# One addition and two fused passes for a unit's masks and maxima, and one lookup for both halves of an expert index, in an eight-core decoder trunk

## The chip, the cores and the metric

The kernel runs on all 8 cores of one Trainium2 chip. Each core computes 64 of the 512 tokens of the output. The metric is the device time of the slowest core in microseconds (us). The median of three runs of the kernel before is 1072.66 us (1069.92 to 1081.89).

## The reference, cut to what matters

The trunk has two layers: differential attention and then PEER experts, sliding-window attention and then PEER experts, each followed by a layer norm. Two parts of it matter here. In differential attention a softmax is taken over masked scores; in PEER every token and head looks up 16 of 16384 experts, by the best 16 sums of two lists of 16 keys.

```
s = jnp.einsum('bqhpd,bkhpd->bhpqk', qi, k) * scale
s = jnp.where((kpos[None, :] <= qpos[:, None])[None, None, None], s, -jnp.inf)
p = jax.nn.softmax(s, axis=-1)
a = p[:, :, 0] - lam * p[:, :, 1]
...
s1, i1 = lax.top_k(sc[:, :, 0], K)
s2, i2 = lax.top_k(sc[:, :, 1], K)
cand = (s1[..., :, None] + s2[..., None, :]).reshape(Tb, PK_HEADS, K * K)
cidx = (i1[..., :, None] * PK_N_KEYS + i2[..., None, :]).reshape(Tb, PK_HEADS, K * K)
top_s, pos = lax.top_k(cand, K)
eidx = jnp.take_along_axis(cidx, pos, axis=-1)
g = jax.nn.softmax(top_s, axis=-1)
u = u_emb[eidx]
hval = jax.nn.gelu(jnp.einsum('thkd,td->thk', u, xb), approximate=False)
return jnp.einsum('thk,thkd->td', g * hval, v_emb[eidx])
```

## The kernel before, in words

A core works on 256 token places in 8 blocks of 32: blocks 0 to 5 in layer 0 (128 places of window and the 64 own ones), blocks 6 and 7 in layer 1 (the own ones). A token has 8 heads in PEER. Four quarters of the 128 partitions hold two heads each, so that a block is 128 partitions wide with 2 x 16 = 32 expert steps (`hh` is 0 or 1, `k` runs from 0 to 31).

First the projections of the attention run for all 512 places on TensorE (`project`, `project_values`), while VectorE splits weights and rotates keys and queries (`split_low`, `rope`). Then comes the long part, 8 x 32 = 256 steps `(m, k)`, each with the same four parts on four engines:

- GpSimd issues a gather (L533): for each partition one row of 8 KB (an expert's u and v), 1 MB in all, into one of the 6 slots of `ring`. It waits until TensorE is done with the step that lies 6 before it, and at `k` = 0 and 16 for the 16 indices of the next half (`idx_ready`).
- VectorE multiplies the u half by the token and adds it up (`dot`, L1331), as soon as the slot has landed.
- ScalarE makes the expert's weight of it (`weigh`, L1067 and L1071).
- TensorE adds the weighted v half to the block's sums (`sum_experts`, L737).

All other work is hung between these steps by a plan, `plan(engine, m)`: a table that says behind which step of which block each engine does which stage. Each engine goes through its own list in order. Two kinds of stage are touched here.

- **Units.** The attention of a block has two units of four heads, 12 in all. TensorE writes a unit's scores to two banks of `cb` (2 x 384 or 2 x 512 columns), VectorE adds the masks and takes the maxima (`maxima`, L1361 to L1367), ScalarE takes the exponentials (`exps`, L963), and VectorE combines the two maps (`combine`). Units 0 to 3 lie before the steps, 4 to 11 in blocks 0 to 2. `maxima` adds the mask `pad` over all columns, adds the causal mask `after` over the last 128, reduces to the negated maximum and multiplies by the scale.
- **Routes.** A block's expert indices are made by `route(m, stage)` on VectorE in six parts for each `hh`: part 0 the top 16 of both lists of keys, part 1 the top 16 of their 256 sums, part 2 the ranks, part 3 and part 4 the lookup of the first and of the second half of the index (L1258 to L1262: compare, multiply, reduce, over 16 x 16 elements each; part 4 also writes `eidx`, L1265 and L1272), part 5 the gates. `route_plan` takes the step of each part. For block 1 the parts of `hh` = 0 lie behind steps 27, 28, 29, 29, 30 and 31 of block 0; for blocks 6 and 7 behind steps 25, 26, 27, 27, 28 and 28 of the block before; for blocks 2 to 5 they follow each other, one behind each step, from the middle of the block before or sooner. `route_first` does block 0's first half in two times eight experts, so that the first gather can start on eight.

## Time and profile before

| what | value |
|---|---|
| median of three runs | 1072.66 us |
| the profiled execution | 1078.8 us |
| its span on the slowest core (core 1) | 1077.0 us |
| spans of the eight cores | 1061.7 to 1077.0 us |
| VectorE busy (core 1) | 659.2 us, 61% |
| TensorE busy | 552.0 us, 51% |
| ScalarE busy | 431.4 us, 40% |
| GpSimd busy | 295.1 us, 27% |
| read from HBM | 311.19 MB |

All rows are of core 1. A busy time is the sum over an engine's instructions; a row of a timeline gives the start in us, the duration, the engine, the line, and in brackets how long the engine had been idle and what ended it. The DMA share is the mean busy share of the core's 16 DMA engines.

### The profile page before, as it was taken

How to read it: one execution, taken by the hardware profiler on the slowest of the kernel's cores; microseconds unless marked ns; L12 is line 12 of the kernel's file. 1: busy time of each engine (PE TensorE's matmuls, PEld its weight loads, DVE VectorE, ACT ScalarE, POOL GpSimd, SP SyncE). 2: the span in 40 equal slices, each digit the busy share in tenths (PEclk: the TensorE clock that was granted, in tenths of full speed). 3: DMA queues.
4: the chain of work that ended last, by engine and by line, in shares of the span. 5: the costliest groups of instructions: out<-in, count | busy, mean ns of one | idle time of the engine just before them, and what ended most of it. 6: DMA issues, size and time to landing. Idle time of an engine off the chain costs nothing.

```text
span 1077.0 us, 13675 instructions; the slowest of 8 cores (1061.7 to 1077.0 us)
## 1 busy us (share of the span) xinstructions
PE 552.0 (51%) x4994; PEld 267.0 (25%) x4994; DVE 659.2 (61%) x1597; ACT 431.4 (40%) x1019; POOL 295.1 (27%) x263
## 2 busy tenths in 40 slices
PE   4898963356335555446345113373566356733332
PEld 3786741112112112113112000030333023310000
DVE  3656236666687786886476125864665875678344
ACT  3665324354536536455325112152433343343222
POOL 0000002332323343233223114334423332233440
PEclk9899985567566666567566555565666666665555
DMA  6449602999699999999999999999999899889994
GB/s 186 145 133 291 205 30 78 314 334 330 232 305 338 301 337 332 321 343 303 340 327 341 318 335 337 340 335 331 341 335 310 309 324 344 280 293 324 339 340 200
DMA packets 45475, 312.34 MB, mean 290 GB/s; under 512 B 5464, under 2 KB 6360, under 8 KB 11488
## 3 DMA queue, kind: packets, MB, share of 16 engines
q0 software_dynamic: 36864, 268.45, 74.3%
q1 hardware_dynamic: 8544, 43.02, 12.9%
q8 instruction: 39, 0.64, 0.2%
q14 instruction: 28, 0.23, 0.1%
HBM read 311.19 MB, written 0.26 MB: 289 GB/s over the span
## 4 chain that ended last, share of the span: by engine, by line
DMA 34%; PE 25%; DVE 25%; ACT 11%; issue 4%; POOL 1%; SPq 0%; POOLq 0%; ACTq 0%; DVEq 0%
DMA ring<-in_pk_uv,ew_eidx 32%; DVE ring L1331 8%; PE accA L737 6%; DMA da_w<-in_da_w 3%; ACT ew_by_token L1099 2%; ACT ew_gelu L1067 2%; ACT ew_diag L1071 1%; PE accB L691 1%; PE cb L651 1%; PE cb L858 1%; DVE ew_stats L1411 1%; PE cb L869 1%; ACT L1067 1%; POOL ring L533 1%; ACT L963 1%
## 5 line engine op out<-in xcount | busy, mean ns | idle before, releaser
L533 POOL DMA_INDIRECT ring<-in_pk_uv,ew_eidx x256 | 294.3, 1149 | 757.9 <-PE accA L737 562.0
L737 PE MATMUL accA<-ring,ew_diag 128*32 128x256 f32 x2048 | 247.4, 574 | 463.9 <-ACT ew_diag L1071 460.4
L1331 DVE SCALAR_TENSOR_TENSOR ring<-ring,ew_xrep 128x1024 f32<-128x1024 f32 x256 | 310.0, 1223 | 212.8 <-DMA ring<-in_pk_uv,ew_eidx 211.0
L1067 ACT ACTIVATE ew_gelu<-sel,ew_h 128x32 f32<-128x32 f32 x256 | 81.8, 320 | 424.4 <-DVE ring L1331 420.1
L737 PEld LDWEIGHTS accA<-ring,ew_diag 128*32 128x32 f32 x2048 | 53.9, 134 | 628.0 <-ACT ew_diag L1071 578.4
L1071 ACT ACTIVATE ew_diag<-ew_gelu,ew_gates 128x32 f32<-128x32 f32 x256 | 82.3, 321 | 9.2
L1339 DVE TENSOR_TENSOR da_whl<-da_w,da_whl 128x1024 fp32r<-128x1024 f32 x24 | 29.3, 1221 | 20.5 <-ACT da_whl L937 20.5
L1099 ACT ACTIVATE ew_by_token<-cb 32x256 f32<-32x256 f32 x48 | 18.0, 375 | 44.5 <-PE cb L651 17.9
L937 ACT ACTIVATE da_whl<-da_w 128x1024 fp32r<-128x1024 f32 x24 | 25.3, 1059 | 25.3 <-DMA da_w<-in_da_w 25.0
L1067 ACT ACT_TABLE_LOAD x27 | 34.6, 1283 | 0.5
L691 PE MATMUL accB<-ew_wq,ew_xTb 128*32 128x256 f32 x384 | 32.6, 500 | 0.5 <-ACT ew_xTb L1021 0.5
L570 PE MATMUL accA<-da_xh,da_whl 128*128 128x512 f32 (+1 forms) x64 | 23.7, 370 | 17.4 <-DVE da_xl L1522 13.8
L651 PE MATMUL cb<-da_wo,da_oT 128*32 128x256 f32 x384 | 28.6, 461 | 0.4 <-ACT da_oT L1003 0.4
L1405 DVE SCALAR_TENSOR_TENSOR ew_xB<-ew_xB,ew_by_token 32x1024 f32<-32x1024 f32 x8 | 9.7, 1213 | 23.4 <-ACT ew_by_token L1099 23.4
L571 PE MATMUL accA<-da_xl,da_whl 128*128 128x512 f32 (+1 forms) x64 | 23.1, 361 | 0.0
L572 PE MATMUL accA<-da_xh,da_whl 128*128 128x512 f32 (+1 forms) x64 | 22.9, 358 | 0.0
L1213 DVE MAX8 ew_top<-ew_sc 128x8 f32<-128x128 f32 x32 | 7.8, 284 | 24.5 <-ACT ew_sc L1042 24.5
L570 PE MATMUL accB<-da_xh,da_whl 128*128 128x512 f32 (+1 forms) x64 | 21.4, 335 | 0.3 <-DVE da_whl L1339 0.3
L572 PE MATMUL accB<-da_xh,da_whl 128*128 128x512 f32 (+1 forms) x64 | 21.2, 332 | 0.0
L571 PE MATMUL accB<-da_xl,da_whl 128*128 128x512 f32 (+1 forms) x64 | 21.2, 332 | 0.0
L1331 DVE DVE_READ_ACCUMULATOR ring<-ring,ew_xrep 128x1 f32 x256 | 20.8, 81 | 0.0
L1361 DVE TENSOR_TENSOR cb<-cb,da_pad 128x1024 f32<-128x1024 f32 (+1 forms) x12 | 13.7, 1141 | 11.5 <-PE cb L611 11.5
(232 smaller groups left out, 998.1 us busy)
## 6 DMA issues: line engine op xcount, KB each, us to landing
da_w<-in_da_w SPq DMA_DIRECT2D x24, 512.0 KB, 4.9
ew_sw_w<-in_sw_w SPq DMA_DIRECT2D x1, 5120.0 KB, 24.8
da_wo<-in_da_w_o SPq DMA_DIRECT2D x4, 1024.0 KB, 9.8
ring<-in_pk_uv,ew_eidx POOLq DMA_INDIRECT x256
ew_wo<-in_sw_w_o SPq DMA_DIRECT2D x1, 4096.0 KB, 39.3
ew_wq<-in_pk_wq SPq DMA_DIRECT2D x1, 4096.0 KB, 45.8
ew_wq<-in_pk_wq SPq DMA_DIRECT2D x1, 3072.0 KB, 13.4
da_x_stage<-in_x_t SPq DMA_DIRECT2D x4, 512.0 KB, 9.7
```

The costliest lines, as they stand in the source:

```text
L533: pool.indirect_dma_start(out=ring[s % RING], out_offset=None, in_=a[f"pk_uv{int(m >= BLOCKS0)}"], in_offset=bass.IndirectOffsetOnAxis(ap= ...
L570: pe.matmul(part, whl[:, slot, 0, cols], xh[:, c, toks], start=(c == 0), stop=False)
L571: pe.matmul(part, whl[:, slot, 0, cols], xl[:, c, toks], start=False, stop=False)
L572: last = pe.matmul(part, whl[:, slot, 1, cols], xh[:, c, toks], start=False, stop=(c == C - 1))
L651: last = pe.matmul(bank[quad], oT0[:, c], wo[:, c, cols], start=(c == 0), stop=(c == HEADS - 1))
L691: last = pe.matmul(accB[quad, 1, 0:D // QUARTERS], xTb[:, c], wq[:, c, cols], start=(c == 0), stop=(c == C - 1))
L737: pe.matmul(accA[quad, m % 2, 0:D // QUARTERS], diag[:, s % 4], ring[s % RING][:, D:][:, cols], start=(k == 0), stop=(k == STEPS - 1)).the ...
L1067: act.activation(spread[:, s % 4], sel[:], ACT.Gelu, scale=h[:, m % 2, at]).then_inc(gelu_done, 1)
L1071: act.activation(diag[:, s % 4], spread[:, s % 4], ACT.Copy, scale=gates[:, m % 2].rearrange("p a b -> p (a b)")[:, at]).then_inc(diag_rea ...
L1099: last = act.activation(by_token[part, cols], bank[quad, 0:D // QUARTERS], ACT.Copy)
L1331: dve.scalar_tensor_tensor(out=u, in0=u, scalar=1.0, in1=xrep[:, b], op0=ALU.mult, op1=ALU.mult, accum_out=h[:, b, k:k + 1]).then_inc(dot_ ...
L1339: dve.tensor_tensor(whl[:, g % SLOTS, 1], w[:, g % W_RING], whl[:, g % SLOTS, 0].bitcast(F32), ALU.subtract).then_inc(wl_ready, 1)
```

## The change

`maxima` adds `after` first, and then makes one fused pass for each of the two maps: it adds `pad`, multiplies by the negated scale, writes that back, and takes the minimum on the way. ScalarE's exponential takes its scale as -1. The lookup of both halves is done over 2 x 16 x 16 elements at once, in the place of `scratch` that the top-16 passes have left; a route has five parts in place of six, so the plan's tables shrink by one entry.

```diff
+        equal = scratch[:, 0:2 * K * K].rearrange("p (a b c) -> p a b c", a=2, b=K)
...
-        ROUTE_PARTS = 6
+        ROUTE_PARTS = 5
...
-                parts.append(route_plan(engine, 1, [{0: 27, 1: 28, 2: 29, 3: 29, 4: 30, 5: 31}], 25))
+                parts.append(route_plan(engine, 1, [{0: 27, 1: 28, 2: 29, 3: 30, 4: 31}], 25))
...
-                parts.append(route_plan(engine, m + 1, [{0: 25, 1: 26, 2: 27, 3: 27, 4: 28, 5: 28}, {0: 29, 1: 30}], 23))
+                parts.append(route_plan(engine, m + 1, [{0: 25, 1: 26, 2: 27, 3: 27, 4: 28}, {0: 29, 1: 30}], 23))
...
             def exps(s):
...
-                act.wait_ge(nmax0_ready, s + 1)
+                act.wait_ge(nmax0_ready, 2 * (s + 1))
...
                     last = act.activation(E0[:, r, 0:L], cb[:, r, 0:L], ACT.Exp, bias=nmax0[:, s % 2, r:r + 1],
-                                          scale=SCALE, accum_out=rsum0[:, s % 2, r:r + 1])
+                                          scale=-1.0, accum_out=rsum0[:, s % 2, r:r + 1])
...
-                elif part < 5:
-
-                    eq, half = cand[:, hh], part - 3
-                    own.link(dve.tensor_tensor(eq, rank[:, half].unsqueeze(2).broadcast_to([P, K, K]),
-                                               iota_rank[:].unsqueeze(1).broadcast_to([P, K, K]), ALU.is_equal))
-                    own.link(dve.tensor_tensor(eq, eq, idf[:, half, hh].unsqueeze(1).broadcast_to([P, K, K]),
+                elif part == 3:
+
+                    own.link(dve.tensor_tensor(equal, rank[:].unsqueeze(3).broadcast_to([P, 2, K, K]),
+                                               iota_rank[:].unsqueeze(1).unsqueeze(1).broadcast_to([P, 2, K, K]),
+                                               ALU.is_equal))
+                    own.link(dve.tensor_tensor(equal, equal, idf[:, :, hh].unsqueeze(2).broadcast_to([P, 2, K, K]),
                                                ALU.mult))
-                    own.link(dve.tensor_reduce(eij[:, half], eq, AX.X, ALU.add))
-                    if half == 0:
-                        return
+                    own.link(dve.tensor_reduce(eij[:], equal, AX.X, ALU.add))
                     own.link(dve.scalar_tensor_tensor(out=eidf[:], in0=eij[:, 0], scalar=float(NK), in1=eij[:, 1],
                                                       op0=ALU.mult, op1=ALU.add))
...
                 dve.wait_ge(s0_done, s + 1)
-                own.link(dve.tensor_tensor(cb[:, 0:2, 0:L], cb[:, 0:2, 0:L],
-                                           pad[:, 0:L].unsqueeze(1).broadcast_to([P, 2, L]), ALU.add))
                 at = P - TB - (Q0 + b * TB - (L - P))
                 own.link(dve.tensor_tensor(cb[:, 0:2, L - P:L], cb[:, 0:2, L - P:L],
                                            after[:, at:at + P].unsqueeze(1).broadcast_to([P, 2, P]), ALU.add))
-                own.link(dve.tensor_reduce(nmax0[:, s % 2], cb[:, 0:2, 0:L], AX.X, ALU.max, negate=True))
-                dve.tensor_scalar(nmax0[:, s % 2], nmax0[:, s % 2], SCALE, None, ALU.mult).then_inc(nmax0_ready, 1)
+                for r in range(2):
+                    dve.tensor_tensor_reduce(out=cb[:, r, 0:L], in0=cb[:, r, 0:L], in1=pad[:, 0:L], scale=-SCALE,
+                                             scalar=-NEG, op0=ALU.add, op1=ALU.min,
+                                             accum_out=nmax0[:, s % 2, r:r + 1]).then_inc(nmax0_ready, 1)
```

`route_first` has the same lookup over 2 x 8 x 16 elements, twice: 3 passes in place of 6 before the first eight indices and again before the second eight. Blocks 6 and 7 have the parts of their second half (`hh` = 1) behind steps 2, 2 and 6 of their own block in place of 2, 2, 3 and 6.

On VectorE, at the end of block 5 (from the ranks of part 2 to the index of block 6), the order before is this; L1331 is the dot of step 28.

```order
L1254 CAST ew_rank<-ew_half_u 128x32
L1258 TENSOR_TENSOR ew_scratch<-ew_rank,iota_rank 128x256
L1260 TENSOR_TENSOR ew_scratch<-ew_scratch,ew_idf 128x256
L1262 TENSOR_REDUCE ew_eij<-ew_scratch 128x16
L1331 SCALAR_TENSOR_TENSOR ring,ew_h<-ring,ew_xrep 128x1024
L1258 TENSOR_TENSOR ew_scratch<-ew_rank,iota_rank 128x256
L1260 TENSOR_TENSOR ew_scratch<-ew_scratch,ew_idf 128x256
L1262 TENSOR_REDUCE ew_eij<-ew_scratch 128x16
L1265 SCALAR_TENSOR_TENSOR ew_eidf<-ew_eij 128x16
L1272 CAST ew_eidx<-ew_eidf 128x16
```

And at the same place of VectorE in the changed kernel, where the dot has line 1329:

```order
L1255 CAST ew_rank<-ew_half_u 128x32
L1258 TENSOR_TENSOR ew_scratch<-ew_rank,iota_rank 128x512
L1261 TENSOR_TENSOR ew_scratch<-ew_scratch,ew_idf 128x512
L1263 TENSOR_REDUCE ew_eij<-ew_scratch 128x32
L1264 SCALAR_TENSOR_TENSOR ew_eidf<-ew_eij 128x16
L1271 CAST ew_eidx<-ew_eidf 128x16
L1329 SCALAR_TENSOR_TENSOR ring,ew_h<-ring,ew_xrep 128x1024
```

The dot of step 28 has moved from the middle of the lookup to behind the index.

On VectorE in block 1, around the maxima of unit 6 and the second half's index of the same block, the order before is this.

```order
L1258 TENSOR_TENSOR ew_scratch<-ew_rank,iota_rank 128x256
L1260 TENSOR_TENSOR ew_scratch<-ew_scratch,ew_idf 128x256
L1262 TENSOR_REDUCE ew_eij<-ew_scratch 128x16
L1331 SCALAR_TENSOR_TENSOR ring,ew_h<-ring,ew_xrep 128x1024
L1361 TENSOR_TENSOR cb<-cb,da_pad 128x1024
L1364 TENSOR_TENSOR cb<-cb,da_after 128x2x128
L1366 TENSOR_REDUCE da_nmax<-cb 128x2
L1367 TENSOR_SCALAR da_nmax<-da_nmax 128x2
L1258 TENSOR_TENSOR ew_scratch<-ew_rank,iota_rank 128x256
L1260 TENSOR_TENSOR ew_scratch<-ew_scratch,ew_idf 128x256
L1262 TENSOR_REDUCE ew_eij<-ew_scratch 128x16
L1265 SCALAR_TENSOR_TENSOR ew_eidf<-ew_eij 128x16
```

And there in the changed kernel (ISA stands for the fused pass and for the reading of its minimum):

```order
L1258 TENSOR_TENSOR ew_scratch<-ew_rank,iota_rank 128x512
L1261 TENSOR_TENSOR ew_scratch<-ew_scratch,ew_idf 128x512
L1263 TENSOR_REDUCE ew_eij<-ew_scratch 128x32
L1264 SCALAR_TENSOR_TENSOR ew_eidf<-ew_eij 128x16
L1271 CAST ew_eidx<-ew_eidf 128x16
L1329 SCALAR_TENSOR_TENSOR ring,ew_h<-ring,ew_xrep 128x1024
L1360 TENSOR_TENSOR cb<-cb,da_after 128x2x128
L1363 ISA cb,da_nmax<-cb,da_pad 128x512
L1363 ISA da_nmax 128x1
L1363 ISA cb,da_nmax<-cb,da_pad 128x512
L1363 ISA da_nmax 128x1
```

The whole lookup now stands before the dot and the maxima; before, its second half stood behind them.

## Rows read from the trace of the kernel before

**Rows 1.** The page, part 2 (the span in 40 slices) and part 3 (queues).
```profile
DMA  6449602999699999999999999999999899889994
GB/s 186 145 133 291 205 30 78 314 334 330 232 305 338 301 337 332 321 343 303 340 327 341 318 335 337 340 335 331 341 335 310 309 324 344 280 293 324 339 340 200
...
q0 software_dynamic: 36864, 268.45, 74.3%
```

**Rows 2.** Windows: busy us (count) of PE, PEld, DVE, ACT, POOL; clock; DMA share; GB/s.
```profile
280.00:300.00 20.00, 5.50 (x38) 1.37 (x42) 13.21 (x48) 5.00 (x14) 6.35 (x6) 0.50 0.56 195
...
330.00:340.00 10.00, 9.55 (x116) 4.45 (x116) 7.63 (x13) 3.23 (x10) 4.91 (x4) 0.70 0.89 282
340.00:480.00 140.00, 71.72 (x836) 28.27 (x828) 110.64 (x303) 72.41 (x171) 47.48 (x44) 0.66 0.99 328
...
850.00:860.00 10.00, 3.12 (x24) 0.61 (x24) 9.53 (x40) 2.03 (x7) 4.30 (x4) 0.50 0.72 237
...
960.00:970.00 10.00, 3.25 (x24) 0.61 (x24) 9.49 (x41) 2.03 (x7) 4.31 (x4) 0.50 0.69 211
```

**Rows 3.** GpSimd's timeline: the issues behind four of its long waits.
```profile
178.46 1.09 POOL L533 DMA_INDIRECT ring<-in_pk_uv,ew_eidx  x1 [176.88 <-DVE ew_eidx L1318]
...
289.56 1.67 POOL L533 DMA_INDIRECT ring<-in_pk_uv,ew_eidx  x1 [15.63 <-PE accA L737]
...
852.77 0.94 POOL L533 DMA_INDIRECT ring<-in_pk_uv,ew_eidx  x1 [10.37 <-PE accA L737]
...
962.60 0.93 POOL L533 DMA_INDIRECT ring<-in_pk_uv,ew_eidx  x1 [9.78 <-PE accA L737]
```

**Rows 4.** VectorE's groups by line and shape, whole span.
```profile
L1331 DVE SCALAR_TENSOR_TENSOR ring<-ring,ew_xrep 128x1024 f32<-128x1024 f32 x256 | 310.0, 1223 | 212.8 <-DMA ring<-in_pk_uv,ew_eidx 211.0
...
L1331 DVE DVE_READ_ACCUMULATOR ring<-ring,ew_xrep 128x1 f32 x256 | 20.8, 81 | 0.0
...
L1258 DVE TENSOR_TENSOR ew_scratch<-ew_rank,iota_rank 128x256 f32<-128x256 f32 x30 | 12.7, 424 | 0.2
...
L1376 DVE SCALAR_TENSOR_TENSOR da_E<-da_E,da_ratio 128x512 f32<-128x512 f32 x8 | 6.0, 752 | 0.3
...
L1348 DVE TENSOR_TENSOR da_rot_k<-accB,da_cos 128x512 f32<-128x512 f32 x4 | 2.8, 692 | 8.5 <-ACT da_swapped L947 8.5
```

**Rows 5.** VectorE's timeline at the ends of block 0 and block 5.
```profile
276.02 0.48 DVE L1213 MAX8 ew_top<-ew_sc 128x8 f32<-128x128 f32 x2
...
289.11 0.17 DVE L1272 CAST ew_eidx<-ew_eidf 128x16 uint32<-128x16 f32 x1
...
848.13 0.42 DVE L1258 TENSOR_TENSOR ew_scratch<-ew_rank,iota_rank 128x256 f32<-128x256 f32 x1
...
849.50 1.23 DVE L1331 SCALAR_TENSOR_TENSOR ring<-ring,ew_xrep 128x1024 f32<-128x1024 f32 x1
...
850.65 0.42 DVE L1258 TENSOR_TENSOR ew_scratch<-ew_rank,iota_rank 128x256 f32<-128x256 f32 x1
...
852.32 0.17 DVE L1272 CAST ew_eidx<-ew_eidf 128x16 uint32<-128x16 f32 x1
```

**Rows 6.** VectorE's timeline, the first lookup.
```profile
175.86 0.29 DVE L1311 TENSOR_TENSOR ew_scratch<-ew_rank,iota_rank 128x128 f32<-128x128 f32 x1
...
177.80 0.17 DVE L1316 SCALAR_TENSOR_TENSOR ew_eidf<-ew_eij 128x8 f32<-128x8 f32 x1
```

**Rows 7.** VectorE's timeline in block 1, a unit's maxima.
```profile
317.82 1.23 DVE L1361 TENSOR_TENSOR cb<-cb,da_pad 128x1024 f32<-128x1024 f32 x1
319.09 0.43 DVE L1364 TENSOR_TENSOR cb<-cb,da_after 128x256 f32<-128x256 f32 x1
319.55 1.22 DVE L1366 TENSOR_REDUCE da_nmax<-cb 128x2 f32<-128x1024 f32 x1
320.81 0.25 DVE L1367 TENSOR_SCALAR da_nmax<-da_nmax 128x2 f32<-128x2 f32 x1
320.89 0.42 DVE L1258 TENSOR_TENSOR ew_scratch<-ew_rank,iota_rank 128x256 f32<-128x256 f32 x1
```

More of the change, by code:

```diff
@@ L505, in plan @@
                 parts.append(repeat_plan(engine, m + 1, 23))
-                parts.append(route_plan(engine, m + 1, [{0: 25, 1: 26, 2: 27, 3: 27, 4: 28, 5: 28}, {0: 29, 1: 30}], 23))
+                parts.append(route_plan(engine, m + 1, [{0: 25, 1: 26, 2: 27, 3: 27, 4: 28}, {0: 29, 1: 30}], 23))
             if m >= BLOCKS0:
-                parts.append(route_plan(engine, m, [{}, {2: 2, 3: 2, 4: 3, 5: 6}]))
+                parts.append(route_plan(engine, m, [{}, {2: 2, 3: 2, 4: 6}]))
             if m + 1 == BLOCKS:
@@ L1308, in route_first @@
                     own.link(dve.tensor_copy(rank[:, :, eight], half_u[:, :, eight]))
-                    eq = cand[:, 0, eight]
-                    for half in range(2):
-                        own.link(dve.tensor_tensor(eq, rank[:, half, eight].unsqueeze(2).broadcast_to([P, 8, K]),
-                                                   iota_rank[:].unsqueeze(1).broadcast_to([P, 8, K]), ALU.is_equal))
-                        own.link(dve.tensor_tensor(eq, eq, idf[:, half, 0].unsqueeze(1).broadcast_to([P, 8, K]),
-                                                   ALU.mult))
-                        own.link(dve.tensor_reduce(eij[:, half, eight], eq, AX.X, ALU.add))
+                    eq = cand[:].rearrange("p a b c -> p (a b c)")[:, K * K:].rearrange("p (a b c) -> p a b c", a=2, b=8)
+                    own.link(dve.tensor_tensor(eq, rank[:, :, eight].unsqueeze(3).broadcast_to([P, 2, 8, K]),
+                                               iota_rank[:].unsqueeze(1).unsqueeze(1).broadcast_to([P, 2, 8, K]),
+                                               ALU.is_equal))
+                    own.link(dve.tensor_tensor(eq, eq, idf[:, :, 0].unsqueeze(2).broadcast_to([P, 2, 8, K]), ALU.mult))
+                    own.link(dve.tensor_reduce(eij[:, :, eight], eq, AX.X, ALU.add))
                     own.link(dve.scalar_tensor_tensor(out=eidf[:, eight], in0=eij[:, 0, eight], scalar=float(NK),
```

## The prediction

> **What bounds the kernel now.** I read the page's strip of 40 slices first. From the eighth slice (189 us) to the last but one, the DMA engines are busy at 9 of 10 or more nearly everywhere and mostly move 300 to 344 GB/s; queue q0, the 256 gathers, has 268.45 of the 312 MB [rows 1]. One gather of 1 MB at 340 GB/s takes 3.1 us, 256 of them 790 us. So from 178 us on the kernel ends when the bytes are through, plus whatever time the DMA engines stand idle. The change moves no byte. It can gain only where they idle, or where they start.
>
> The second view is therefore the table of windows, to find the idle stretches. At 280 to 300 us the share is 0.56 (8.8 us idle), at 330 to 340 us 0.89 (1.1 us), at 850 to 860 us 0.72 (2.8 us), at 960 to 970 us 0.69 (3.1 us) [rows 2]. In the third view, GpSimd's timeline, three of these have a long wait that ends in a burst of issues: 15.63 us until 289.56, 10.37 us until 852.77, 9.78 us until 962.60 [rows 3]. The rows name TensorE as releaser, but TensorE had long been done; the fourth view, VectorE's timeline, shows the index written at 289.11 and 852.32, each for 0.17 us, and the issue 0.28 us after it is there [rows 3, 5]. These are the first gathers of blocks 1, 6 and 7: they wait for `eidx`, and that is VectorE's work. The fourth idle stretch, 330 to 340 us, follows one (311 to 334 us) in which VectorE goes from instruction to instruction with gaps of 0.04 us, as the sample [rows 7] shows it, so the dots come late and the slots of the ring too. At all other places VectorE waits for the gathers (211.0 us in all before the dots [rows 4]), and what it saves there becomes more waiting.
>
> **The lookup, all of it.** Before, three passes over 256 elements for each half: from 848.13 to 849.50 is 1.37 us for three [rows 5], 2.74 us for six; one takes 424 ns [rows 4] and stands 0.46 us behind the one before. After, three passes over 512 elements. A plain pass over 512 elements takes 692 ns [rows 4], with the same gap of 0.04 us 0.73 us, three 2.19 us. A lookup saves 0.55 us; there are 15. In `route_first` six passes over 128 elements take 1.94 us, from 175.86 to 177.80 [rows 6]; three over 256 take 3 x 0.46 = 1.38 us and save 0.56 us. Bounds: the passes read through patterns of one more dimension, which the trace shows nowhere at this size. From below, 0.69 us a pass (saving 0.67); from above, twice the pass over 256, 0.92 us, a saving of nothing. I take 0.73, since passes over 256 with broadcast operands cost what their element count says.
>
> **The maxima.** Before, one unit at 512 columns takes 3.07 us, from 317.82 to 320.89 [rows 7]: 1.27 for `pad`, 0.46 for `after`, 1.26 for the reduction, 0.08 for the scale until the next starts. After, 0.46 for `after` and two fused passes over 512. No row shows this pass. The nearest is the multiply-add over 512 elements at 752 ns [rows 4]; the dot, also with an accumulator that is read out behind it, hides its read-out (81 ns) within its duration: the next instruction starts 1.15 us after it [rows 5]. So 0.75 us each, 1.96 us for the unit, a saving of 1.1 us; for units 0 to 3 with 384 columns somewhat less. Bounds: from below 0.69 us a pass (1.84 us); from above 1.30 us (3.06 us, no saving), what the dot takes for 1024 elements with its read-out in full, as if a pass took two cycles for an element. Near 0.75, since the dot with two streams and an accumulator is as fast per element as a plain pass: 1223 ns for 1024 against 692 for 512 [rows 4].
>
> That row bears on a rule that speaks against the change. The Trainium skill (Vector Engine (DVE) Microarchitecture Reference, Points that are easy to get wrong) says that an operation of the scalar-tensor-tensor shape with two SBUF sources that are not bf16 runs at half throughput, since no port is left for the accumulator's readback. The dot is such an operation, and its row contradicts the rule. If the fused pass went at that rate all the same, the maxima would save nothing and the sum below would be 5.1 us in place of 5.6.
>
> **What lies on the path.**
> 1. The first gather. `route_first` runs straight from the keys' scores to the issue at 178.46 us, and ends GpSimd's wait of 176.88 us [rows 3]. Its first lookup is on that path: 0.56 us. Units 0 to 2 lie before it in spans where VectorE waits; unit 3 and the second eight indices come behind the first issue, while the first gather is on its way. They cost and save nothing; without that cover unit 3 would be worth 1 us.
> 2. Block 1's index. The merged lookup stands behind the dot of step 30, as the last part of the old one did. From 276.02 to 289.11 us VectorE is in one chain that ends in the index [rows 5]; it gets shorter by the lookup's 0.55 us, and the idle stretch has 8.8 us to give. 0.55 us.
> 3. Block 1 itself. VectorE is late from 311 to 334 us. Unit 6's maxima (1.1 us) and a lookup (0.55) lie there, 1.65 us against 1.1 us of idle DMA at 330 to 340 us [rows 2]. I take the smaller, 1.1 us. Bounds 0 and 1.65.
> 4. Blocks 6 and 7. Here the order counts for more. The old index was written behind the dot of step 28; the new one is written before it. That dot takes 1.15 us, from 849.50 to 850.65 [rows 5]. With the lookup's 0.55 the index comes 1.70 us sooner: at 850.6 in place of 852.3. Block 6's first gather needs the slot of step 26 and the second that of step 27; both dots stand before the lookup. The third needs step 28, whose dot now starts near 850.8 us in place of 849.5 and frees its slot some 1.3 us later. By then two gathers, 6.2 us of work, are in the queue, so this costs nothing. 1.70 us of the idle 2.8, and the same of the 3.1 in block 7: 3.40 us. What is late next is still the index, by 1.1 and 1.4 us.
> 5. Elsewhere the plan's tables bring parts one step forward or shift them against the units. For blocks 2 to 5 the index comes ten and more steps before it is needed. One exponential of the gates (`route_exp`) in block 3 now stands between a square root and the gelu and loads a table of its own; ScalarE is busy 40% of the span, and five gathers are under way meanwhile. Nothing.
>
> Sum: 0.56 + 0.55 + 1.1 + 3.40 = 5.6 us. The profiled execution, 1078.8 us, would take 1073.2. It lies 6.1 us above the median of three; from the median 1072.7 it gives **1067.1 us**.
>
> **Rivals.**
> - *VectorE sets the pace of blocks 1 to 3 although the DMA share is full.* At 340 to 480 us the share is 0.99, but the engines move 328 GB/s [rows 2], while a late slice has 340 [rows 1]; a shallow queue could leave engines waiting inside their packets. For it: VectorE is busy 110.64 of 140 us there. Against: of the eight slices before the last ten, where VectorE has less to do, five are below 336 too. The 12th to 19th slice (296 to 511 us) have a mean of 322 GB/s; at 340 they would take 11 us less. VectorE's own savings in them are six units (6.6 us) and some five lookups (2.8 us), 9.4 us, of which 1.1 is in the sum. Time: 1067.1 - 8.3 = 1058.8 us. Chance 0.13.
> - *The advance of the index doesn't arrive.* If the last slots, not the index, set when the queue fills again, or other waits close in behind it, only items 1 and 2 count: 1.1 us, 1071.6 us. Against: the issue follows the index within 0.3 us each time. Chance 0.12.
> - *The fused pass is dear, and the kernel slower.* Its price is not in the trace. VectorE has to do six units from 300 to 500 us, where it is the late engine much of the time. From 1.3 us a pass it costs instead of saving; the other items (4.5 us) are eaten at about 1.7 us. At 2.5 us a pass, twice the dot over twice the elements, a unit takes 5.5 us, 2.4 more than before, 14.4 us over six units, less 4.5: 1082.6 us. Against: no pass of VectorE in the trace takes over 1.3 us. Chance 0.05.
>
> **How the numbers follow.** The forecast has 0.70, its own range 1064 to 1071. What a measurement here can tell from no change is about 1%, 10.7 us. Faster by more than that is below 1062: most of the first rival and a little of the forecast, 0.12. Slower by more than that is the third rival, 0.05. Within 1%: 0.83. The range: 1072.7 less 1.1 leaves 1071.6, and runs of one kernel spread from 1070 to 1082, so 1074 above; below it reaches half into the first rival, 1059.
>
> **What would show it.** Right: the fused pass at 0.7 to 0.8 us and passes of 0.69 us in the lookup; the first issue about 0.6 us sooner; in block 5 and 6 the index written before the dot of step 28, and a DMA share at each of the two idle stretches higher by 0.17; the whole stretch from 340 to 480 us unchanged in GB/s. Wrong: a GB/s there nearer 340 (first rival); equal idle times with an earlier index (second); a fused pass above 1.3 us (third).

## The result and the profile after

The changed kernel takes 1068.18 us (median of 20 runs, 1065.45 to 1074.75); the kernel before, run beside it, 1074.57 us (20 runs). The ratio is 0.9935, with a 95% interval of 0.9914 to 0.9956: 0.65% faster, 7 us, where the forecast was 5.6 us or 0.52%. The total came out as forecast. Its terms did not, and that is what the rest is about.

The page of the changed kernel, part 2 (the same two lines as [rows 1]) and the span:

```profile
span 1066.3 us, 13624 instructions; the slowest of 8 cores (1052.2 to 1066.3 us)
...
DMA  7449603999699999999999999999999998889994
GB/s 197 140 132 297 231 4 89 327 334 338 225 320 329 324 337 338 334 333 335 343 334 335 330 338 331 341 331 347 335 340 303 316 322 316 288 310 333 343 339 180
```

From the 12th to the 21st slice (some 290 to 560 us) the GB/s are 320 to 343, with a mean of 333; before they were 301 to 343, with a mean of 325 [rows 1]. The DMA shares are 9 in both.

VectorE's groups by line and shape, whole span (columns as in [rows 4]). The passes of the lookup cost 0.69 us as forecast. The fused pass costs 713 ns at 512 columns:

```profile
L1329 DVE SCALAR_TENSOR_TENSOR ring<-ring,ew_xrep 128x1024 f32<-128x1024 f32 x256 | 310.5, 1224 | 235.6 <-DMA ring<-in_pk_uv,ew_eidx 233.6 <-issue 0.2
...
L1363 DVE CUSTOM_DVE_ANT_0 cb<-cb,da_pad 128x512 f32<-128x512 f32 x16 | 10.8, 713 | 0.3
...
L1258 DVE TENSOR_TENSOR ew_scratch<-ew_rank,iota_rank 128x512 f32<-128x512 f32 x15 | 10.3, 689 | 0.2
...
L1363 DVE CUSTOM_DVE_ANT_0 cb<-cb,da_pad 128x384 f32<-128x384 f32 x8 | 4.3, 582 | 0.1
...
L1363 DVE DVE_READ_ACCUMULATOR2_ANT da_nmax<- 128x1 f32 x24 | 3.3, 139 | 0.0
```

VectorE waits 233.6 us for gathers ahead of the dots; before it was 211.0 [rows 4]. Its busy time fell by about as much, from 659.2 to 638.3 us, and the kernel became shorter all the same.

VectorE's timeline in block 1, unit 6, which answers to [rows 7]:

```profile
314.90 0.43 DVE L1360 TENSOR_TENSOR cb<-cb,da_after 128x256 f32<-128x256 f32 x1
315.36 0.70 DVE L1363 CUSTOM_DVE_ANT_0 cb<-cb,da_pad 128x512 f32<-128x512 f32 x1
315.98 0.14 DVE L1363 DVE_READ_ACCUMULATOR2_ANT da_nmax<- 128x1 f32 x1
315.98 0.73 DVE L1363 CUSTOM_DVE_ANT_0 cb<-cb,da_pad 128x512 f32<-128x512 f32 x1
316.62 0.14 DVE L1363 DVE_READ_ACCUMULATOR2_ANT da_nmax<- 128x1 f32 x1
316.62 0.17 DVE L1276 TENSOR_SCALAR ew_eij<-ew_shifted 128x16 f32<-128x16 f32 x1
```

From 314.90 to 316.62 is 1.72 us, against 3.07 [rows 7]: a unit saves 1.35 us, not 1.1. What counts for a chain is the distance of starts (0.62 and 0.64 us for a fused pass), not the duration of the row (0.70 and 0.73), since the next instruction starts before the row ends.

GpSimd's timeline in the changed kernel, the first issue of block 6 and the four behind it, and the first of block 7 (compare the two last lines of [rows 3]):

```profile
839.86 1.97 POOL L534 DMA_INDIRECT ring<-in_pk_uv,ew_eidx  x1 [8.64 <-DVE ew_eidx L1271]
842.11 0.94 POOL L534 DMA_INDIRECT ring<-in_pk_uv,ew_eidx  x1 [0.27 <-issue]
843.31 1.68 POOL L534 DMA_INDIRECT ring<-in_pk_uv,ew_eidx  x1 [0.27 <-PE accA L738]
846.42 0.93 POOL L534 DMA_INDIRECT ring<-in_pk_uv,ew_eidx  x1 [1.43 <-PE accA L738]
850.04 0.93 POOL L534 DMA_INDIRECT ring<-in_pk_uv,ew_eidx  x1 [2.69 <-PE accA L738]
...
950.40 1.67 POOL L534 DMA_INDIRECT ring<-in_pk_uv,ew_eidx  x1 [8.06 <-DVE ew_eidx L1271]
```

The waits are 1.73 and 1.72 us shorter than before (10.37 and 9.78 [rows 3]), almost exactly the 1.70 us of the forecast. But the first to the fifth issue now take 10.18 us, and before they took 7.74, from the 852.77 of [rows 3] to the last of these rows:

```profile
853.97 1.49 POOL L533 DMA_INDIRECT ring<-in_pk_uv,ew_eidx  x1 [0.27 <-issue]
855.74 0.94 POOL L533 DMA_INDIRECT ring<-in_pk_uv,ew_eidx  x1 [0.27 <-issue]
856.94 0.94 POOL L533 DMA_INDIRECT ring<-in_pk_uv,ew_eidx  x1 [0.27 <-PE accA L737]
860.51 0.93 POOL L533 DMA_INDIRECT ring<-in_pk_uv,ew_eidx  x1 [2.63 <-PE accA L737]
```

The idle stretches themselves hardly shrank. Placed as in [rows 2] against the first issue of block 6 and of block 7, the changed kernel's windows have a DMA share of 0.77 and 0.72, against 0.72 and 0.69 before; the forecast wanted 0.17 more in each:

```profile
837.10:847.10 10.00, 3.24 (x24) 0.60 (x24) 8.46 (x32) 1.46 (x6) 5.27 (x4) 0.50 0.77 252
947.80:957.80 10.00, 3.19 (x24) 0.55 (x24) 8.67 (x32) 1.40 (x5) 5.23 (x4) 0.50 0.72 240
```

VectorE's timeline of the changed kernel at this place says why the later issues are late: the dot of step 28 stands behind the index, and the gates stand right behind that dot and wait for ScalarE's tanh, so that the dot of step 29 starts at 842.97, 3.17 us behind the one ahead of it:

```profile
836.94 0.69 DVE L1258 TENSOR_TENSOR ew_scratch<-ew_rank,iota_rank 128x512 f32<-128x512 f32 x1
837.67 0.69 DVE L1261 TENSOR_TENSOR ew_scratch<-ew_scratch,ew_idf 128x512 f32<-128x512 f32 x1
838.39 0.69 DVE L1263 TENSOR_REDUCE ew_eij<-ew_scratch 128x32 f32<-128x512 f32 x1
839.12 0.17 DVE L1264 SCALAR_TENSOR_TENSOR ew_eidf<-ew_eij 128x16 f32<-128x16 f32 x1
...
839.42 0.17 DVE L1271 CAST ew_eidx<-ew_eidf 128x16 uint32<-128x16 f32 x1
839.80 1.23 DVE L1329 SCALAR_TENSOR_TENSOR ring<-ring,ew_xrep 128x1024 f32<-128x1024 f32 x1 [0.21 <-issue]
840.96 0.08 DVE L1329 DVE_READ_ACCUMULATOR ring<-ring,ew_xrep 128x1 f32 x1
841.96 0.17 DVE L1276 TENSOR_SCALAR ew_eij<-ew_shifted 128x16 f32<-128x16 f32 x1 [0.93 <-ACT ew_shifted L1048]
...
842.97 1.22 DVE L1329 SCALAR_TENSOR_TENSOR ring<-ring,ew_xrep 128x1024 f32<-128x1024 f32 x1
```

To see all cores at once I took the start times of the 256 gather issues from GpSimd's timeline of each core. The distance of two issues, as the median over the eight cores of the profiled execution (us); issue 32 is the first of block 1, 192 the first of block 6:

```
                     0-255   0-32  32-64  64-96  96-188  188-192  192-196  200-204  208-220
before               866.7  108.8  102.1   99.7   340.1    16.79     7.74    11.31     45.3
after                857.9  106.8   99.6   98.5   339.5    15.07    10.16    13.48     43.7
```

The first issue itself lies anywhere from 172.7 to 178.5 us before (median 176.6) and from 168.3 to 177.5 after (median 173.2), core by core within one execution, so 0.6 us can't be read from it. (From issue 208 to 220 there is more to be told below.) The profiles of lookup_only and behind28_early1 below were taken in an execution that was slowed on cores 4 to 7, so their rows are medians of cores 0 to 3.

Two cautions for reading such a table. The medians of parts need not add up to the median of the whole: issues 0 to 96 in one piece took 310.42 us before and 303.05 after, 7.4 us less, while the three parts say 5.7. And in issues 96 to 188, where none of the moves below lies, the medians of all runs below lie between 337.2 and 340.1, so a long distance is good to some 2 us.

With that, the gain is in blocks 0 to 2 (issues 0 to 96: 5.7 to 7.4 us less), where the forecast had some 2 us. Blocks 5 to 7 show the advance of the index (16.79 to 15.07) and behind it two losses (7.74 to 10.16, 11.31 to 13.48). From issue 188 to 208 the changed kernel takes 66.8 us, 3.0 more than the 63.8 before; from 188 to the last issue 215.1 against 215.9.

At the end of block 0 VectorE's chain to block 1's index (its first and last row, as in [rows 5]):

```profile
272.78 0.48 DVE L1214 MAX8 ew_top<-ew_sc 128x8 f32<-128x128 f32 x2
...
285.30 0.17 DVE L1271 CAST ew_eidx<-ew_eidf 128x16 uint32<-128x16 f32 x1
```

It takes 12.52 us, against 13.09 before.

### The profile page after: what moved, and what is told of

Same layout as the page of the kernel before. It is cut to its first block, busy times and chain, and to the rows that moved or that the text cites. A ratio compares the mean times of both kernels' runs of the same rounds, so it can differ in the third digit from the quotient of the medians.

```text
span 1066.3 us, 13624 instructions; the slowest of 8 cores (1052.2 to 1066.3 us)
## 1 busy us (share of the span) xinstructions
PE 548.2 (51%) x4994; PEld 266.1 (25%) x4994; DVE 638.3 (60%) x1558; ACT 434.4 (41%) x1020; POOL 301.5 (28%) x263
## 4 chain that ended last, share of the span: by engine, by line
DMA 31%; DVE 28%; PE 23%; ACT 11%; issue 5%; POOL 1%; SPq 0%; DVEq 0%; ACTq 0%; POOLq 0%
DMA ring<-in_pk_uv,ew_eidx 29%; DVE ring L1329 10%; PE accA L738 5%; DMA da_w<-in_da_w 2%; ACT ew_by_token L1100 2%; PE cb L652 2%; ACT ew_gelu L1068 2%; PE accB L692 1%; ACT ew_diag L1072 1%; POOL ring L534 1%; DVE ew_stats L1409 1%; ACT ew_xrep L1059 1%; DVE ew_scratch L1219 1%; PE cb L859 1%; ACT L1068 1%
## 5 line engine op out<-in xcount | busy, mean ns | idle before, releaser
L534 POOL DMA_INDIRECT ring<-in_pk_uv,ew_eidx x256 | 300.6, 1174 | 739.6 <-PE accA L738 510.0
L1329 DVE SCALAR_TENSOR_TENSOR ring<-ring,ew_xrep 128x1024 f32<-128x1024 f32 x256 | 310.5, 1224 | 235.6 <-DMA ring<-in_pk_uv,ew_eidx 233.6
L1337 DVE TENSOR_TENSOR da_whl<-da_w,da_whl 128x1024 fp32r<-128x1024 f32 x24 | 29.3, 1221 | 20.6 <-ACT da_whl L938 20.6
L692 PE MATMUL accB<-ew_wq,ew_xTb 128*32 128x256 f32 x384 | 30.4, 473 | 0.5 <-ACT ew_xTb L1022 0.5
L964 ACT ACTIVATE da_E<-cb,da_nmax 128x512 f32<-128x512 f32 (+1 forms) x24 | 15.5, 649 | 9.9 <-DVE da_nmax L1363 9.8
```

The source lines that it names most:

```text
L534: pool.indirect_dma_start(out=ring[s % RING], out_offset=None, in_=a[f"pk_uv{int(m >= BLOCKS0)}"], in_offset=bass.IndirectOffsetOnAxis(ap= ...
L692: last = pe.matmul(accB[quad, 1, 0:D // QUARTERS], xTb[:, c], wq[:, c, cols], start=(c == 0), stop=(c == C - 1))
L1329: dve.scalar_tensor_tensor(out=u, in0=u, scalar=1.0, in1=xrep[:, b], op0=ALU.mult, op1=ALU.mult, accum_out=h[:, b, k:k + 1]).then_inc(dot_ ...
L1337: dve.tensor_tensor(whl[:, g % SLOTS, 1], w[:, g % W_RING], whl[:, g % SLOTS, 0].bitcast(F32), ALU.subtract).then_inc(wl_ready, 1)
```

## The experiments

All were run in 5 rounds beside the kernel before, each with its own interval. Times of different groups of runs are compared by their ratios to the kernel before; the changed kernel has 0.9935.

### Each half of the change alone

lookup_only is the changed kernel with the old maxima (the lines of `maxima` and `exps` put back); maxima_only is the kernel before with those lines of the changed kernel.

```diff
-                act.wait_ge(nmax0_ready, s + 1)
+                act.wait_ge(nmax0_ready, 2 * (s + 1))
...
-                                          scale=SCALE, accum_out=rsum0[:, s % 2, r:r + 1])
+                                          scale=-1.0, accum_out=rsum0[:, s % 2, r:r + 1])
...
+                for r in range(2):
+                    dve.tensor_tensor_reduce(...)
```

> The changed kernel with the maxima and the exponentials of the kernel before: only the lookup of both halves at once, and the order that it brings. As the prediction has it (the earlier index counts), this keeps 0.56 + 0.55 + some 0.5 + 3.40 = about 5 us of the gain, so it runs 5 us under the kernel before and 1 to 2 us over the changed one. The rival that the traces of before and after suggest (VectorE sets the pace of blocks 0 to 2 and the earlier index of blocks 6 and 7 is given back) expects 1 to 2.5 us under the kernel before, and 4 to 6 us over the changed one.

> The kernel before with the addition and two fused passes for the maxima, and nothing of the lookup. As the prediction has it, only unit 6 lies on the path: 1.1 us under the kernel before. By the rival (VectorE sets the pace of blocks 0 to 2) the five or six units in these blocks count with most of their 1.35 us each: 5 to 7 us under the kernel before, which is nearly the whole gain of the changed one.

Measured: lookup_only 0.9993 (0.9975 to 1.0011); maxima_only 0.9956 (0.9932 to 0.9980). Distances of issues:

```
                     0-255   0-32  32-64  64-96  96-188  188-192  192-196  200-204  208-220
lookup_only          865.8  107.8  102.0  102.4   338.9    15.07     9.86    13.25     43.5
maxima_only          857.7  107.2  100.9   97.2   338.5    16.79     7.73    11.29     45.3
```

From the first to the last issue, the maxima alone take off 9.0 us, both parts together 8.8, the lookup alone 0.9. The forecast of 5 us for the lookup and 1.1 for the maxima has fallen: the maxima have 4.7 us by their ratio (uncertainty 2.6), the lookup 0.8 (uncertainty 1.9). lookup_only has the earlier index (16.79 to 15.07) with no gain in time: what the forecast's fourth item counted is given back. The rival's numbers, 5 to 7 us for the maxima and 1 to 2.5 us for the lookup, lie within both intervals, though both middles are below them.

### Which units count

The old maxima for some units of the changed kernel: `s < 4` in first4_old_maxima, `s >= 4` in late8_old_maxima.

```diff
+                if s < 4:
+                    own.link(dve.tensor_tensor(cb[:, 0:2, 0:L], cb[:, 0:2, 0:L],
+                                               pad[:, 0:L].unsqueeze(1).broadcast_to([P, 2, L]), ALU.add))
...
+                if s < 4:
+                    own.link(dve.tensor_reduce(nmax0[:, s % 2], cb[:, 0:2, 0:L], AX.X, ALU.max, negate=True))
+                    dve.tensor_scalar(nmax0[:, s % 2], nmax0[:, s % 2], SCALE, None, ALU.mult).then_inc(nmax0_ready, 2)
+                    return
```

> The changed kernel with the maxima of units 0 to 3 by the four operations of the kernel before, those of units 4 to 11 by the fused passes. The prediction holds that units 0 to 3 lie where VectorE waits or behind the first issue: within 0.5 us of the changed kernel. The rival (the first issue comes earlier, 173.4 us against 176.4 on the mean of the cores, because of these units) expects it 2 to 3 us slower than the changed kernel, with the first issue near 176.

> The changed kernel with the maxima of units 4 to 11 by the four operations of the kernel before, those of units 0 to 3 by the fused passes. The prediction counts one unit of these eight: 1.1 us slower than the changed kernel. The theory that VectorE's work in blocks 0 to 2 counts expects 4 to 6 us slower, nearly all of what the run with the old maxima everywhere lost, and in the stretches where these units stand (issues 4 to 8, 24 to 28, 72 to 76) each about 1 us longer.

Measured: first4_old_maxima 0.9966 (0.9951 to 0.9981), late8_old_maxima 1.0013 (0.9984 to 1.0042). Units 4 to 11 are worth 0.78% or 8.4 us with an uncertainty of about 3.8 us, all that the change brought. Four stretches of issues show a unit's saving whole (after, and late8_old_maxima less after):

```
issues             24-28   40-44   72-76   88-92
after              14.64   18.48   13.90   16.46
late8 less after   +1.47   +1.41   +1.38   +1.62
```

Each is about the 1.35 us of a unit. Not all stretches are like that: 4 to 8, which the expectation named too, is 0.75 us longer, and some others are shorter. From issue 32 to 96 (102.7 and 100.7 us for the two parts) the six units there cost 5.3 us of the 8.1 us that they add to VectorE's work. In block 0 the two units' time is nearly all taken back in front of block 1's first issue (28 to 32: 1.68 us shorter; 0 to 32 in all 0.3 longer). Taken in one piece, issues 0 to 96 are 310.4 us here, as in the kernel before, against 303.1 in the changed one. So the time of the maxima counts in blocks 1 and 2, though the DMA engines are busy 0.99 of the time.

This does not mean that VectorE is always busy there. Two of the four stretches in the changed kernel, issues 40 to 44 and 72 to 76, columns as in [rows 2]:

```profile
307.34:325.84 18.50, 5.47 (x56) 1.15 (x40) 17.86 (x38) 10.02 (x20) 4.72 (x4) 0.51 0.96 348
411.05:424.94 13.89, 7.89 (x139) 3.65 (x137) 8.32 (x18) 9.36 (x23) 4.86 (x4) 0.84 1.00 336
```

VectorE is busy 17.86 of 18.50 us in the first and only 8.32 of 13.89 in the second, and both grow by a unit's full saving when it is undone. What the runs show is that a delay in front of a dot reaches the issues; how it passes through the ring where VectorE has time to spare was not tested apart. For units 0 to 3 the time says 3.3 us with an uncertainty of 2.8, as the rival has it, while the distances between issues hardly differ (858.6 against 857.9) and in the profile the first issue is at 174.0 us in the median of the cores against 173.2 in the changed kernel, not near 176. This stays open.

### The order at the ends of blocks 5 and 6

index_behind28 writes the index behind the dot of step 28, as the kernel before did; gates_at29 keeps the index where the change put it and moves the gates behind the dot of step 29; second_at5 moves the second half's lookup from behind step 2 to behind step 5. The first two act at the ends of blocks 5 and 6, on the index of blocks 6 and 7; the last acts in blocks 6 and 7 themselves. (The expectations say blocks 5, 6 and 7 for all three.) In the diff the lines with + stand in this order:

```diff
-                parts.append(route_plan(engine, m + 1, [{0: 25, 1: 26, 2: 27, 3: 27, 4: 28}, {0: 29, 1: 30}], 23))
+                parts.append(route_plan(engine, m + 1, [{0: 25, 1: 26, 2: 27, 3: 28, 4: 28}, {0: 29, 1: 30}], 23))
+                parts.append(route_plan(engine, m + 1, [{0: 25, 1: 26, 2: 27, 3: 27, 4: 29}, {0: 29, 1: 30}], 23))
...
-                parts.append(route_plan(engine, m, [{}, {2: 2, 3: 2, 4: 6}]))
+                parts.append(route_plan(engine, m, [{}, {2: 2, 3: 5, 4: 6}]))
```

> The changed kernel with the merged lookup and the index of blocks 5, 6 and 7 behind the dot of step 28, as the kernel before wrote it. As the prediction has it, the 1.15 us of that dot are lost at block 6 and at block 7: 2.3 us over the changed kernel. By the rival (what the index gains, the later dots of steps 28 and 29 and their gates give back) it is within 0.7 us of the changed kernel, with the stretch from block 6's first to its eighth issue shorter by 1 to 2 us.

> The changed kernel with the second half's lookup of blocks 5, 6 and 7 behind the dot of step 5 instead of step 2. As the prediction has it, nothing stands behind that lookup that counts: the time stays within 0.5 us. By the rival (the whole lookup between the dots of steps 2 and 3 puts dot 3 some 1.1 us later, with it the ring slots and TensorE's work for the next block) the kernel gains 1 to 2.5 us over the changed one, and the starts of the dots of steps 2 and 3 in block 6 lie 2 us apart instead of 4.2.

> The changed kernel with one step of the plan moved: in blocks 5, 6 and 7 the gates stand behind the dot of step 29 instead of 28. The theory (the early index of blocks 6 and 7 is given back because the dots and gates behind it come later: the stretch from the 188th to the 192nd issue became 1.72 us shorter, that from the 192nd to the 196th 2.42 us longer) expects that the second number shrinks to about 1.3 or less, once in each of two blocks: about 2 us under the changed kernel. The rival (the later dots alone, not the gates' wait for ScalarE, give it back) expects no change, within 0.5 us.

Measured: index_behind28 0.9942 (0.9917 to 0.9966), second_at5 0.9923 (0.9887 to 0.9959), gates_at29 0.9928 (0.9903 to 0.9954). None can be told from 0.9935 by the time. For index_behind28 the forecast expected 2.3 us more; the ratio says 0.8 us, with an uncertainty of 3.5, and decides nothing. For gates_at29 2 us less were expected; the ratio says 0.8, as little of a decision. The distances are sharper: in the changed kernel the eight cores have 15.07 or 15.08 us from 188 to 192, and 10.16 to 10.18 from 192 to 196.

```
                     0-255   0-32  32-64  64-96  96-188  188-192  192-196  200-204  208-220
index_behind28       855.4  107.1   98.6   98.0   339.4    16.57     7.73    12.00     42.1
second_at5           854.7  107.1   98.0   98.0   339.8    15.07    10.16    10.97     42.1
gates_at29           853.5  106.7   99.3   97.3   339.5    15.08     9.20    11.98     42.1
```

Behind step 28 the index comes 1.5 us later, and 192 to 196 is 2.43 us shorter: the later index is the better one there by 0.9 us. With the gates behind 29, 0.96 us of the 2.42 come back, near the 0.93 us for which the gates had waited. So both causes, the gates' wait and the later dots, are real and neither is alone; what is left, 1.46 us, is about what the index gained. The second half's lookup has a part in the second loss: with it behind step 5, 200 to 204 is 2.5 us shorter. But it is not the whole cause, as the stretch is also 1.5 us shorter in the two runs that leave this lookup where it was. From 188 to 208 each of the three moves alone brings the 66.8 us back to 64.1 to 64.3, near the 63.8 of the kernel before: they mend the same delay, and their gains can't be added. The dots of steps 2 and 3 in block 6, VectorE's timeline, in the kernel before, the changed one and second_at5:

```profile
872.81 1.23 DVE L1331 SCALAR_TENSOR_TENSOR ring<-ring,ew_xrep 128x1024 f32<-128x1024 f32 x1
...
875.91 1.22 DVE L1331 SCALAR_TENSOR_TENSOR ring<-ring,ew_xrep 128x1024 f32<-128x1024 f32 x1
```

```profile
862.35 1.23 DVE L1329 SCALAR_TENSOR_TENSOR ring<-ring,ew_xrep 128x1024 f32<-128x1024 f32 x1
...
866.55 1.22 DVE L1329 SCALAR_TENSOR_TENSOR ring<-ring,ew_xrep 128x1024 f32<-128x1024 f32 x1
```

```profile
859.45 1.23 DVE L1329 SCALAR_TENSOR_TENSOR ring<-ring,ew_xrep 128x1024 f32<-128x1024 f32 x1
...
861.18 1.23 DVE L1329 SCALAR_TENSOR_TENSOR ring<-ring,ew_xrep 128x1024 f32<-128x1024 f32 x1
```

3.10, 4.20 and 1.73 us. A stage stands whole between two dots; merging two half stages lengthened that gap by 1.1 us. The expectation's 0.5 us at most for second_at5 and the rival's 1 to 2.5 us can't be told apart by the time (1.3 us, uncertainty 4.5), but the issues are 2.5 us closer, as the rival said.

### A second effect: TensorE's clock behind the 208th issue

In all three, 208 to 220 is 42.1 us on most cores (7, 5 and 6 of eight, counted by 208 to 212 being under 16 us) and some 45 on the others; before, it is 45.3 on all but one. In the changed kernel 208 to 212 takes the long 17.06 us on all eight. The two kinds of core in index_behind28 differ by 3.3 us from 208 to 220 and stand side by side in one execution of one kernel. Windows of index_behind28, core 0 (42.0 us) and core 5 (45.3 us), columns as in [rows 2]:

```profile
core 0: us, PE busy (x) PEld busy (x) DVE busy (x) ACT busy (x) POOL busy (x), PEclk, DMA share, GB/s
...
888.00:892.00 4.00, 1.98 (x10) 1.42 (x10) 0.75 (x4) 3.86 (x13) 0.94 (x1) 0.50 1.00 342
892.00:896.00 4.00, 3.94 (x23) 2.59 (x24) 0.00 (x0) 1.60 (x4) 0.94 (x1) 0.81 1.01 377
896.00:900.00 4.00, 2.80 (x24) 0.95 (x28) 3.62 (x6) 1.56 (x5) 1.52 (x1) 0.61 0.97 313
```

```profile
core 5: us, PE busy (x) PEld busy (x) DVE busy (x) ACT busy (x) POOL busy (x), PEclk, DMA share, GB/s
...
888.00:892.00 4.00, 3.92 (x20) 2.15 (x18) 0.00 (x0) 2.44 (x7) 0.94 (x1) 0.50 1.03 403
892.00:896.00 4.00, 4.00 (x18) 2.62 (x18) 0.81 (x2) 0.00 (x0) 0.00 (x0) 0.50 0.93 293
896.00:900.00 4.00, 3.19 (x30) 0.92 (x30) 4.00 (x7) 2.20 (x7) 2.02 (x2) 0.50 0.38 76
```

This is where TensorE does the window attention of the next block, and VectorE and the ring wait for it. On core 0 the granted clock is 0.50 (1.2 GHz) in the first row and 0.81 in the second; on core 5 it stays at 0.50, and the DMA share falls to 0.38 in the third row. The same matmuls take 325 and 448 ns in TensorE's groups of these stretches:

```profile
L838 PE MATMUL cb<-ew_v,ew_et_a 128*128 128x64 f32 x8 | 1.9, 325 | 0.1
```

```profile
L838 PE MATMUL cb<-ew_v,ew_et_a 128*128 128x64 f32 x8 | 2.8, 448 | 0.1
```

The profiles of all 14 kernels on 8 cores agree: on the 30 cores on which 208 to 212 takes under 16 us the granted clock is 0.65 to 0.87 in the stretch from 8 to 10 us behind the 208th issue, and on the other 82 it is 0.50 from 4 to 18 us behind it. There is a third kind: in the changed kernel five of the cores with the long 208 to 212 need only 43.5 to 43.8 us from 208 to 220, the other three 45.8 to 45.9, and on the five the clock rises some 20 us behind the 208th issue. That the clock is the cause of these differences is read from the traces, not tested apart. What decides between the kinds on a core was not found.

### The index of block 1, and combinations

early_block1 moves block 1's lookup and index from behind step 30 to behind step 27, with the parts ahead of them, so that no dot stands between; the gates go from behind 31 to behind 29:

```diff
-                parts.append(route_plan(engine, 1, [{0: 27, 1: 28, 2: 29, 3: 30, 4: 31}], 25))
+                parts.append(route_plan(engine, 1, [{0: 27, 1: 27, 2: 27, 3: 27, 4: 29}], 25))
```

The others combine these lines: combined is early_block1 with gates_at29 and second_at5; behind28_at5_early1 has index_behind28 in place of gates_at29; gates29_early1 and behind28_early1 leave out second_at5.

> The changed kernel with block 1's index behind the dot of step 27 instead of step 30 (its gates behind 29). If the index alone keeps the DMA engines idle at 280 to 300 us, three dots of 1.15 us go from its path: 3.4 us under the changed kernel. The rival (the ring slots are late there too, or what the index gains is given back by the later dots, as in blocks 6 and 7) expects 0 to 1 us.

> The changed kernel with three moves at once: block 1's index behind the dot of step 27, the gates of blocks 5 to 7 behind the dot of step 29, the second half's lookup of these blocks behind step 5. If the three are independent, the sum of their effects: with 2 us each for the first two and the 2 to 3 us that the third showed alone in blocks 5 and 6, about 6 us under the changed kernel, near 1061. If each only moves the wait to the next place, no more than 3 us under it.

> As the run with three moves at once, but with the index of blocks 5 to 7 behind the dot of step 28 as in the kernel before, and its gates right behind it. The two runs with one of these moves each were 1.5 to 2 us under the changed kernel. If the order at step 28 costs what the issues show (0.2 and 0.6 us gained there, nothing lost behind it, against 1.72 gained and 2.1 to 2.4 lost), this kernel is level with the other or 1 us faster than it, near 1060. If the early index is worth its 1.7 us once the gates are out of the way, it is 2 us slower than the other.

> The changed kernel with block 1's index behind the dot of step 27 and the gates of blocks 5 to 7 behind the dot of step 29; the second half's lookup stays where it was. By the issues the two are independent: 3.6 us in block 0 and 1 to 2 us in blocks 5 and 6, and the granted clock of TensorE behind the 208th issue as in the run with the gates alone (the stretch from the 208th to the 212th issue 15.4 us on most cores): about 6 us under the changed kernel. If that stretch is 17.1 us on every core, as in the run with three moves, 4 to 5 us under it.

> The changed kernel with block 1's index behind the dot of step 27, and the index of blocks 5 to 7 behind the dot of step 28 as in the kernel before. Independent effects give 3.6 us in block 0 and the 1.5 to 2 us of the run with the second move alone, which had 15.4 us from the 208th to the 212th issue on seven of eight cores: 5 to 6 us under the changed kernel. If a start of block 1 that is moved by 2 us is enough to change the granted clock in block 6, that stretch is 17.1 us on most cores and 3 us of it are lost.

```
                     ratio and 95% interval      0-255   0-32  192-196  200-204  208-220
early_block1         0.9892 (0.9867 to 0.9917)   853.9  103.3    10.24    13.21     44.7
combined             0.9878 (0.9851 to 0.9905)   853.1  102.7     8.88    11.72     45.6
behind28_at5_early1  0.9905 (0.9875 to 0.9934)   852.5  102.8     8.10    11.36     45.3
gates29_early1       0.9869 (0.9844 to 0.9894)   846.3  102.1     8.88    12.09     42.1
behind28_early1      0.9887 (0.9859 to 0.9914)   853.3  103.0     8.11    12.25     43.8
```

early_block1 gains 0.43% or 4.6 us (uncertainty 3.5) over the changed kernel; the distance of issues 0 to 32 shrinks by 3.5 us, the three dots of 1.15. Here the index alone was late. GpSimd's timeline of gates29_early1 at block 1's first issue:

```profile
281.39 1.67 POOL L534 DMA_INDIRECT ring<-in_pk_uv,ew_eidx  x1 [10.73 <-DVE ew_eidx L1271]
```

The wait was 15.63 us in the kernel before [rows 3].

combined is 6.1 us under the changed kernel by its ratio, as expected of a sum, with an uncertainty of 3.7. The issues show that the sum isn't whole: from the first to the last issue it gains 4.8 us, where the three moves alone have 4.0, 4.4 and 3.2. Two reasons can be seen. gates_at29 and second_at5 mend the same delay: 188 to 208 is 63.7 us here, against 64.1 with either alone. And 208 to 220 is 45.6 us, with the low clock on all cores. That stretch is as long in behind28_at5_early1, whose 2.9 us over combined (uncertainty 4.4) don't decide between its two expectations.

gates29_early1, without second_at5, keeps 42.1 us on seven cores and gains 11.6 us from the first to the last issue, 2.3 of them in issues 96 to 188, where no move lies. By its ratio it is 7.1 us under the changed kernel (uncertainty 3.5), where about 6 were expected. It has the lowest median of the study: 1058.28 us (1056.4 to 1060.46), against 1072.66 for the kernel before in the same runs; but its ratio can't be told from those of combined, behind28_early1 and early_block1. behind28_early1 is 5.1 us under the changed kernel, within what was expected. Of its cores 0 to 3 two kept the short stretch, where index_behind28 had it on all four; whether the earlier start of block 1 is the reason stays open.

## Why the prediction was right or wrong

The total was right, 5.6 us forecast and 6.4 measured (7 by the ratio). By its own steps:

- **The prices.** The lookup as forecast: three passes over 512 elements stand 0.73, 0.72 and 0.73 us apart, and block 1's chain to the index went from 13.09 [rows 5] to 12.52 us. The fused pass was mis-sized, forecast 0.75 and measured 0.63 us from start to start, so that a unit saves 1.35 us in place of 1.1. The rival of a dear fused pass is ruled out. 713 ns for 512 elements, with a second source and an accumulator, is within 4% of a plain pass over them (689). The rule of half throughput that the prediction cites is about two sources in SBUF (the Trainium skill, Vector Engine (DVE) Microarchitecture Reference, Points that are easy to get wrong). The fused pass has only one there, as `cb` lies in PSUM, so it does not test the rule; the dot's row does, and contradicts it: 1224 ns for 1024 elements, against 1221 for a plain pass of `split_low` (L1337) over as many.
- **Item 1, the first gather.** The three passes of `route_first` take 1.37 us from start to start, as forecast. Whether 0.57 us arrives at the first issue is hidden by the spread of its start over the cores. Its median came 3.4 us sooner, more than item 1 has; first4_old_maxima leaves open whether units 0 to 3 have a part in that.
- **Item 2, block 1's index.** The chain is 0.57 us shorter, as forecast. early_block1 shows that time there counts in full.
- **Item 3, block 1 itself.** This is the step that failed, and with it the premise that the change can gain only where the DMA engines idle or start, and that at all other places what VectorE saves becomes more waiting. It took the smaller of VectorE's saving and the idle share of one window (1.1 us), and item 5 gave the units in blocks 0 and 2 nothing. Of the 5.7 to 7.4 us that went between issues 0 and 96, nearly all is the maxima of units 4 to 11: with their old form the distance is back at 310.4 us. The first rival named the mechanism, VectorE's time counting in blocks 1 to 3 although the DMA share is full, and gave it 0.13; it is at work, in blocks 1 and 2 (GB/s at 340 to 480 us went from 328 [rows 2] to 333, below its 340; row below). On the eight cores this was 326 to 332 before and 332 to 339 after. Its sum, 8.3 us on top of the 5.6, was too large: in the 6.4 us that came there is nothing of item 4, and 5.7 to 7.4 of VectorE's 9.4. Its reason, engines waiting inside their packets, was not tested.
- **Item 4, blocks 6 and 7.** The index came 1.73 and 1.72 us sooner, as forecast, and nothing of it can be seen at the end: 3.4 us were forecast, lookup_only has the earlier index and gains 0.8 us in all, and from issue 188 to the last the changed kernel is 0.8 us shorter. The sentence that the third gather's later slot "costs nothing" was wrong. Two gathers in the queue cover the first slots, but the dots of steps 28 and 29 and the gates are all later, and with them the slots for the fourth and fifth gather. And the merged lookup of the second half, which the forecast did not look at, puts the next dot 1.1 us later. So the second rival holds for this item, by a wait that closes in behind the index. The DMA share of the two idle stretches, which was to rise by 0.17, rose by 0.05 and 0.03.
- **What was to show it.** GB/s in the stretch from 340 to 480 us was to stay if the forecast was right and to move towards 340 if the first rival was; it moved to 333. This was the right signal, and it spoke against the forecast that the total seemed to confirm.

Between issues 0 and 96 came 5.7 to 7.4 us where items 2 and 3 had 1.65, and of item 4's 3.4 us next to nothing: two errors of 3 to 6 us and of opposite sign made a good total. That the number was right is luck.

The window of the changed kernel from 340 to 480 us, to be read beside the same one in [rows 2]:

```profile
340.00:480.00 140.00, 70.52 (x800) 27.17 (x800) 110.30 (x303) 76.29 (x175) 49.40 (x43) 0.63 0.99 333
```

## What to carry to other kernels

A DMA share of 0.99, as here, does not say that the time of the engine behind the queue costs nothing: look at the bytes per second, undo a saving stage by stage, and see whether the distances of the issues grow. Even a busy share of 0.60 did not mean that VectorE's time was free. When an index or another trigger is moved ahead of a consumer, follow the ring one turn further: the slots that the delayed consumers release are the next trigger. Merging two half stages of a hand-made plan saves passes but makes the gap between two consumers longer, so choose its place anew. Where the index alone is late, as in block 1, put it ahead of the dots: three dots of 1.15 us were worth 3.5 us there. Where the slots are late too, as in blocks 6 and 7, that only moves the wait.

## What the runs showed of the hardware that was not expected

- A fused pass with two sources (one in PSUM, one in SBUF), a write-back and a running minimum took 713 ns for 512 elements and 582 ns for 384, with a read-out of 139 ns that overlaps the next pass: starts lie 0.62 to 0.64 us apart.
- The distance from the 208th to the 212th issue lies either under 16 us (30 of 112 cores) or at 17.1 to 17.3, on cores that run the same kernel in the same execution. The first kind has a granted clock of TensorE of 0.65 to 0.87 from 8 to 10 us behind the 208th issue, the second 0.50. The same matmuls took 325 and 448 ns.
